# A hybrid mLSTM and gated DeltaNet layer on eight cores: another order of TensorE's work within a head's turn

### What does this kernel compute?

```python
h = _rmsnorm(x, g_mix); proj = h @ w_in
cv, conv_buf = _causal_conv(qkv_b, conv_buf, conv_w)
cv = jax.nn.silu(cv)
q_b, k_b = _l2norm(cv[q]), _l2norm(cv[k]); v_b = cv[v]
hb, S = _gated_delta(q_b, k_b, v_b, g, beta, S)
...
# _gated_delta, per chunk:
a_mat = strict_lower(kb @ k^T * decay) + I
sol = triangular_solve(a_mat, [v * beta, kb * exp(gam)])
# scan over chunks:
u = w_v - w_k @ S
S = S * g_last + k_dec^T @ u
```

### What was edited?

Only TensorE's list for the turns of heads 0 to 6 changes; its instructions are the same, and so are the lists of all other engines. The quarters v.0.2, v.1.2, v.1.3, v.2.0 and v.2.1 stand later than before, and v.1.1 stands behind e.4.0. The quarters v.2.2 and v.2.3 come one place forward each: v.2.2 stands where v.2.1 stood, v.2.3 where v.2.2 stood.

```diff
 TURN = {
     "pe": turn("""
         k.0.0 k.0.1 gram.0 r.8 gram.1 gram.2 k.0.2 own k.0.3 u.8 k.1.0 s.8 k.1.1 u.0 k.1.2 rep.0 rep.1 s.0 k.1.3
-        k.2.0 k.2.1 r.1 k.2.2 u.1 k.2.3 s.1 v.0.0 r.2 qb v.0.1 v.0.2 u.2 z.3.0 z.3.1 s.2 e.3.0 z.3.2 v.0.3 z.4.0
-        r.3 e.3.1 e.3.2 v.1.0 u.3 v.1.1 e.4.0 s.3 z.4.1 v.1.2 v.1.3 e.4.1 r.4 z.4.2 z.5.0 u.4 v.2.0 s.4 e.4.2
-        z.5.1 e.5.0 r.5 z.5.2 turn.0 e.5.1 e.5.2 u.5 z.6.0 turn.1 turn.2 s.5 norm_k.0 z.6.1 r.6 v.2.1 u.6 norm_k.1
-        norm_k.2 bc.0 norm_q s.6 v.2.2 e.6.0 r.7 bc.1 v.2.3 z.6.2 bc.2 u.7 vt.0 vt.1 s.7 vt.2 kt.0 qa e.6.1 e.6.2
+        k.2.0 k.2.1 r.1 k.2.2 u.1 k.2.3 s.1 v.0.0 r.2 qb v.0.1 u.2 z.3.0 z.3.1 v.0.2 s.2 e.3.0 z.3.2 v.0.3 z.4.0
+        r.3 e.3.1 e.3.2 v.1.0 u.3 e.4.0 v.1.1 s.3 z.4.1 e.4.1 r.4 z.4.2 z.5.0 v.1.2 u.4 s.4 e.4.2 z.5.1 v.1.3 e.5.0
+        r.5 z.5.2 turn.0 v.2.0 e.5.1 e.5.2 u.5 z.6.0 turn.1 v.2.1 turn.2 s.5 norm_k.0 z.6.1 r.6 v.2.2 u.6 norm_k.1
+        norm_k.2 bc.0 norm_q s.6 v.2.3 e.6.0 r.7 bc.1 z.6.2 bc.2 u.7 vt.0 vt.1 s.7 vt.2 kt.0 qa e.6.1 e.6.2
         kt.1 kt.2 qk"""),
```

### What does the profiler show before the change?

One profiled execution on the slowest core, in us unless ns is written; L12 is line 12 of the kernel. 1 busy time (PEld: TensorE's weight loads), 2 busy tenths in 40 slices (PEclk: granted clock), 3 DMA queues, 4 the chain that ended last, 5 costly groups with the idle time before them and its releaser, 6 DMA issues.

```text
span 932.0 us, 18653 instructions; the slowest of 8 cores (925.9 to 932.0 us)
## 1 busy us (share of the span) xinstructions
PE 881.4 (95%) x7637; PEld 816.1 (88%) x7637; DVE 420.4 (45%) x980; ACT 401.5 (43%) x988; POOL 133.1 (14%) x190
## 2 busy tenths in 40 slices
PE   4698999889999999999999999999999999999996
PEld 2598988889799898998989999888998899999996
DVE  0877430027457375574856757465222512110004
ACT  4742442153655646657374564634426302110023
POOL 2212033112130211302113130100000010000000
PEclk9898999999899898999999999899999999999999
DMA  8111244510110101101011010071696487886780
GB/s 250 60 47 46 86 151 148 172 55 24 46 46 1 47 27 47 49 1 50 24 46 50 2 49 2 13 268 67 232 326 201 142 277 245 283 283 240 253 246 25
DMA packets 32621, 107.81 MB, mean 116 GB/s; under 512 B 3672, under 2 KB 7640, under 8 KB 32152
## 3 DMA queue, kind: packets, MB, share of 16 engines
q1 hardware_dynamic: 31368, 106.08, 34.3%
q10 hardware_dynamic: 1168, 0.52, 0.2%
HBM read 103.86 MB, written 2.73 MB: 114 GB/s over the span
## 4 chain that ended last, share of the span: by engine, by line
PE 84%; ACT 5%; DVE 5%; issue 3%; DMA 2%; POOL 1%; DVEq 0%; ACTq 0%; SPq 0%; POOLq 0%
PE bank L1161 19%; PE bank L1857 17%; PE bank L351 5%; PE bank L611 5%; PE bank L1236 4%; PE bank L633 4%; PE bank L1305 3%; PE bank L1303 2%; PE bank L1192 2%; PE bank L1190 2%; PE bank L1187 2%; PE bank L1210 2%; PE bank L1284 2%; PE bank L1292 1%; DMA block<-in_blocks 1%
## 5 line engine op out<-in xcount | busy, mean ns | idle before, releaser
L1161 PE MATMUL bank<-h_hi,w_lo 128*128 128x344 f32 x384 | 136.1, 355 | 0.0
L1161 PE MATMUL bank<-h_lo,w_hi 128*128 128x344 f32 x384 | 124.2, 323 | 0.0
L1161 PE MATMUL bank<-h_hi,w_hi 128*128 128x344 f32 x384 | 124.1, 323 | 0.0
L1857 PE MATMUL bank<-normed,late_block 128*128 128x136 f32 x640 | 75.1, 279 | 1.2 <-DVE normed L2172 0.7
L1857 PEld LDWEIGHTS bank<-normed,late_block 128*128 128x128 f32 x640 | 74.4, 190 | 1.8 <-DVE normed L2172 0.9
L1161 PEld LDWEIGHTS bank<-h_hi,w_lo 128*128 128x128 f32 x384 | 74.0, 193 | 1.3 <-issue 0.2
L1161 PEld LDWEIGHTS bank<-h_lo,w_hi 128*128 128x128 f32 x384 | 74.1, 193 | 0.3 <-issue 0.2
L1161 PEld LDWEIGHTS bank<-h_hi,w_hi 128*128 128x128 f32 x384 | 73.6, 192 | 0.0
L1126 POOL COPY z<-ident_block 128x96 f32<-128x96 f32 x72 | 26.3, 383 | 233.9 <-PE bank L1305 232.3
L1857 PE MATMUL bank<-u_squared,late_block 128*128 128x136 f32 x512 | 59.5, 279 | 0.0
L1857 PEld LDWEIGHTS bank<-u_squared,late_block 128*128 128x128 f32 x512 | 59.4, 190 | 0.0
(11 more groups left out here) (371 smaller groups left out, 1891.1 us busy)
## 6 DMA issues: line engine op xcount, KB each, us to landing
late_block<-in_blocks SPq DMA_DIRECT2D x130, 512.0 KB, 5.6
block<-in_blocks SPq DMA_DIRECT2D x49, 512.0 KB, 4.4
x<-in_x_cols SPq DMA_DIRECT2D x3, 1376.0 KB, 15.2
x_rows<-in_x_rows SPq DMA_DIRECT2D x8, 448.0 KB, 4.1
x_own<-in_x_cols SPq DMA_DIRECT2D x1, 544.0 KB, 7.5
out_y<-y SPq DMA_DIRECT2D x2, 272.0 KB, 2.1
state_s<-in_S SPq DMA_DIRECT2D x1, 512.0 KB, 4.6
out_S_p<-state ACTq DMA_DIRECT2D x8, 64.0 KB, 1.7
```

What stands on the lines that cost most here:

```text
L1161: ins = pe.matmul(bank[:, 0:GW], w[:, s, k, :], x[:, k, o], start=(k == 0 and i == 0), stop=(k == KT - 1 and i == 2))
L1857: ins = pe.matmul(bank[:, 0:OWN], w[:, k, :], rhs[:, k, :], start=(start and k == 0), stop=(stop and k == KT - 1))
```

### How fast was the old version?

| what | value |
|---|---|
| time, median of 3 runs | 934.88 us (934.48 to 935.88) |
| profiled execution | 933.73 us, span of its slowest core 932.0 us |
| spans of the cores | 925.9 to 932.0 us |
| mean granted TensorE clock of the cores | 0.974 to 0.978 |
| TensorE (PE) busy | 881.4 us (95%) |
| VectorE (DVE), ScalarE (ACT), GpSimd (POOL) busy | 420.4, 401.5, 133.1 us |
| chain that ended last | PE 84%, ACT 5%, DVE 5%, issue 3% |

### Did it help?

Slower: a run takes 4.8% more time than it did.

The kernel with the new order takes 978.71 us (median; 976.4 to 980.03) against 934.68 us before: ratio 1.0475, 95% interval 1.0447 to 1.0503. It is 44 us slower.

What follows compares the result with a forecast made beforehand. The prediction took TensorE to set the pace in the turns of heads 0 to 6, by its work and its clock. -12 us (falls) + 7 us (turns) = -5 us, half a microsecond taken back: about -4.5 us, 930.5 us, range 922 to 940.

Steps and rivals of the forecast that it cites:

- One fall of the clock costs 3.1 us: From u.5 to v.2.2, the second turn at clock 0.50 needs 9.35 us, the fourth at 1.00 6.27 us: 3.1 us.
- Three quarters in the chain of narrow matmuls remove nearly all falls, -12 us: v.1.3, v.2.0 and v.2.1 go into the chain before the falls; nearly all four falls of the slowest core go, -12 us.
- a fall there stood for half a microsecond: New waits between s.3 and v.1.2 may bring a clock fall in some turns; half a microsecond of the gain taken back.
- the way to the other side: TensorE idles between z.4.1, e.4.1 and z.4.2, clock falls in three or four turns: about 940 us; slower by over 0.2%: 0.28.
- z.5.1, a later product of the inverse, can't start sooner, with two quarters fewer ahead of it: VectorE's transposes and ScalarE's e.4.1 eviction keep their order, so z.5.1 starts no sooner, with about 2 us fewer quarters behind it.
- The later links give about 1 us of it back, so +1 us a turn: Filled small waits in later links return about 1 of 2 us; about +1 us a turn, +7 us in seven turns.

### Why was the prediction wrong?

Forecast were 930.5 us (922 to 940), faster; measured were 978.7 us against 934.7 us, 44 us slower. The main cause is TensorE's clock. (A turn is one head's share of the work; a fall is a stretch of a turn at half clock.) The change thins out the stretch from z.4.1 to s.4, which has the products z and e of the inverse's level 4 and the scan's r, u and s: of three quarters of wide matmuls there two leave it (v.1.3 and v.2.0), and v.1.2 moves to its later part. From z.4.1 to z.5.0 TensorE then has narrow products only. In that stretch it waits 0.43 us for VectorE's mask and 0.73 us for transposes that stand behind a convolution step in VectorE's list, and ahead of s.4 it waits 0.37 us for ScalarE's eviction. In 38 of 56 turns the granted clock falls from 1.00 to 0.50 there, 34 us into the turn, right behind the second wait. With half quarters of useless work put into just these three waits, and all else as in the changed kernel, no turn has a fall and the kernel takes 937.7 us. Turns without a fall are as long with this work as without it (57.7 us), so 978.7 - 937.7 = 41 us are what the new falls cost. The same work put among the later links instead, where TensorE has no such waits, gives 992.6 us.

Point by point:

- *One fall of the clock costs 3.1 us.* Right for the kernel before: turns without one take 54.9 us, with one 58.0 us.
- *Three quarters in the chain of narrow matmuls remove nearly all falls, -12 us.* This is the step that failed. The old falls, 40 us into the turn, did go. But the count stayed at 38 of 56 turns (seven turns on each of eight cores), because a new thin place was made 6 us sooner in the turn. In the sum a fall there stood for half a microsecond; it came to 41 us.
- *A fall in the new place was named as the way to the other side, with 940 us.* The mechanism is what happened, the price was not: the 3 us of an old fall were taken over. In the new place a fall mostly costs 8.3 to 10 us (odd turns: 57.7 us without, 66.1 to 67.7 us with), since the clock is low for 17 to 24 us in most of them and not for 6.8 us. In these the later links and their single quarters run at half clock, in the turn shown up to the key norms. With three of those quarters as one block the clock came back right behind the block, and the falls from the waits mostly ended 48 to 51 us into the turn and not 55 to 59.
- *z.5.1, a later product of the inverse, can't start sooner, with two quarters fewer ahead of it.* Right: in turns without a fall the scan's s.4 starts 36.3 us in, before and after, and z.5.1 at 37.0 and 37.3 us.
- *The later links give about 1 us of it back, so +1 us a turn.* Mis-sized. From s.4 to s.5 the turn has got 3.7 us longer for three more quarters of about 1 us each: nothing was given back. A turn without a fall went from 54.9 to 57.7 us (56.6 to 59.3 in even heads), +2.7 us, about 19 us in seven turns where +7 us were forecast. This is more than the old falls had cost, an estimated 14 us (3.1 us in four or five turns of each core). So the forecast of faster would have failed even without the new falls: 937.7 us were measured where no clock falls.

The terms fit the result, as an estimate: -14 us for the old falls, +19 us for the longer turns and +41 us for the new falls are +46 us, and 44 us were measured.

How the idle time and the narrowness of the work share in a fall isn't settled; the extra work fills the waits and makes the stretch denser at once. The kernel before falls in a stretch without a wait, but 40 us into the turn; with only a 0.4 us wait left at s.4, and no quarter from z.4.2 to turn.0, the kernel took 968.6 us. Nor do the runs say why 18 of 56 turns after the change keep their clock, with the same waits, or why 10 of the 38 falls lasted only 3.4 us.

The Trainium skill's page "TensorE: Matmul & The Clock Gate", section "A second HAM failure mode: psum-queue depth-cycling", tells of a kernel in which TensorE idles for very short times between groups of matmuls, so often that its clock swings between its two levels. The trace agrees in part: two waits of 0.43 and 0.73 us stand ahead of the new falls, and the granted clock in a fall is 0.50, the lower of the levels 1.2 and 2.4 GHz; but the falls of the kernel before come without such a wait. The section "HAM oscillation — how this bites in real kernels" of that page of the Trainium skill advises, for matmuls with few rows, to arrange the loop so that TensorE stays warm, or to pad the rows. The run with the padded waits, 937.7 us against 978.7 us, has the same aim in another way, by useless matmuls between the links; padding of rows no run here shows.

### What carries over to other kernels?

Independent wide matmuls between the links of a chain did two things here: they hid other engines' latency (1.5 us of waits a turn appeared without them), and they kept TensorE's clock up (41 us). Before moving them, look at both ends of the move. Read from the lists of VectorE and ScalarE what the vacated place will wait for, and count the plain time of a mask or an eviction too: two of the three waits here were that. A fall in a new place need not cost what an old one did: here the half clock mostly lasted 17 to 24 us and not 6.8 us. If a turn takes one of two lengths in the same trace, compare the granted clock of the two first: filling the wait with useless matmuls is a cheap test of the cause.

### What did the runs show that was not expected?

Adding work in TensorE's three new waits made the kernel 41 us faster (978.7 to 937.7 us), and the same work 6 to 10 us further on in the turn made it 14 us slower (992.6 us), about what the work itself takes there. One quarter's place, v.2.0 between u.4 and s.4 or behind turn.0, was worth 30 us (938.2 and 968.6 us, with v.1.2 and v.1.3 back ahead of e.4.1 in both), while the waits that its absence left were 0.4 us a turn. The turns come in few sharp lengths: on odd heads after the change 57.7, 58.8 and 66.1 to 67.7 us.
